# First expert's token numbers ahead of the others in a hybrid encoder layer with a mixture of experts

**Trace summary.** How to read it: one execution, slowest core, us unless ns; L and a number is a source line. 1 busy time by engine, 2 the same in 40 slices (tenths; PEclk the granted TensorE clock), 3 DMA queues, 4 the chain that set the end, 5 groups by cost and what they waited for, 6 DMA issues and landing times.

```text
span 748.3 us, 12069 instructions
## 1 busy us (share of the span) xinstructions
PE 723.0 (97%) x4424; PEld 625.6 (84%) x4425; DVE 420.6 (56%) x729; ACT 323.7 (43%) x593; POOL 138.2 (18%) x170
## 2 busy tenths in 40 slices
PE   6999999999999997999999999999999999999996
PEld 4987778788788857999988988999999999848885
DVE  6867987894654487324452342444454445467664
ACT  6508659573502134324341331444444334476243
POOL 5466105050001012000000000000000000035320
PEclk9999999999999998999999999999999999999999
DMA  9909914403124188778997595799999999464212
GB/s 307 290 5 338 268 45 153 169 1 121 76 112 170 57 283 264 272 263 312 372 351 246 214 367 195 289 336 356 358 337 334 328 337 369 155 199 134 100 41 85
DMA packets 78162, 168.59 MB, mean 225 GB/s; under 512 B 7581, under 2 KB 19305, under 8 KB 78122
## 3 DMA queue, kind: packets, MB, share of 16 engines
q1 hardware_dynamic: 70128, 141.53, 54.0%
q0 software_dynamic: 4448, 14.62, 6.2%
q10 hardware_dynamic: 3546, 11.91, 4.1%
HBM read 143.99 MB, written 24.05 MB: 225 GB/s over the span
## 4 chain that ended last, share of the span: by engine, by line
PE 94%; issue 2%; DVE 2%; ACT 1%; DMA 0%; POOLq 0%; POOL 0%; DVEq 0%; ACTq 0%
PE bank L745 34%; PE bank L958 33%; PE bank L733 5%; PE bank L967 4%; PE bank L969 4%; PE bank L968 4%; PE bank L878 3%; PE bank L725 3%; PE bank L936 2%; PE bank L979 1%; PE bank L976 1%; DVE regX_r L1582 1%; PE bank L717 1%; ACT regN L1248 0%; DVE regN L1461 0%
## 5 line engine op out<-in xcount | busy, mean ns | idle before, releaser
L745 PE MATMUL bank<-ring_r,regT_r 128*128 128x512 f32 (+1 forms) x648 | 161.7, 384 | 0.0
L745 PEld LDWEIGHTS bank<-ring_r,regT_r 128*128 128x128 f32 x648 | 118.0, 188 | 24.9 <-issue 2.0
L958 PE MATMUL bank<-regT,ring 128*128 128x128 f32 (+1 forms) x1024 | 126.3, 285 | 3.6 <-issue 3.6
L958 PEld LDWEIGHTS bank<-regT,ring 128*128 128x128 f32 x1024 | 124.3, 195 | 6.0 <-issue 5.7
L958 PE MATMUL bank<-regN,ring 128*128 128x128 f32 (+1 forms) x1024 | 123.2, 281 | 0.1
L958 PEld LDWEIGHTS bank<-regN,ring 128*128 128x128 f32 x1024 | 122.1, 191 | 1.1 <-issue 0.5
L643 POOL DMA_INDIRECT regT<-n_scratch,idsi x15 | 13.8, 918 | 296.3 <-PEq L925 203.3
L745 PE MATMUL bank<-regT_r,ring_r 128*128 128x256 f32 (+1 forms) x256 | 65.4, 344 | 1.8 <-POOL ring_r L608 1.7
L1787 DVE TENSOR_TENSOR regR<-regR,bank 128x256 f32<-128x256 f32 x32 | 13.5, 422 | 91.7 <-ACT regR L1291 91.4
L1291 ACT ACTIVATE regR<-bank 128x320 f32<-128x320 f32 x32 | 13.8, 431 | 95.2 <-PE bank L958 95.2
L745 PEld LDWEIGHTS bank<-regT_r,ring_r 128*128 128x128 f32 x256 | 45.4, 195 | 7.3 <-DVE h_r L1467 1.9
(11 more groups left out here) (321 smaller groups left out, 1243.3 us busy)
## 6 DMA issues: line engine op xcount, KB each, us to landing
ring<-in_w_exp_down SPq DMA_DIRECT2D x16, 2048.0 KB, 16.1
ring<-in_w_exp_gate SPq DMA_DIRECT2D x16, 2048.0 KB, 9.2
ring<-in_w_exp_up SPq DMA_DIRECT2D x16, 2048.0 KB, 16.8
ring<-in_w_in SPq DMA_DIRECT2D x3, 2048.0 KB, 12.2
y_scratch<-zeros SPq DMA_DIRECT2D x4, 1408.0 KB, 12.7
y_scratch<-regN ACTq DMA_DIRECT2D x11, 384.0 KB
h<-in_x_sample SPq DMA_DIRECT2D x8, 512.0 KB, 10.4
y_scratch<-zeros SPq DMA_DIRECT2D x4, 1024.0 KB, 11.5
```

Of the source, the lines that this page charges most:

```text
L745: q = nc.tensor.matmul(out, a[i], b[j], start=(k == n == 0), stop=(k == len(terms) - 1 and n == 2))
L958: q = nc.tensor.matmul(bank[b][:, col:col + n], slot3(s)[:, k, f * P:(f + 1) * P], moe["xT", par][:, k, 0:n], start=(k == 0), stop=(k == K ...
```

**Timings so far.**

| what | value |
|---|---|
| median of the runs | 749.79 us |
| the profiled execution's span | 748.3 us |
| TensorE busy (matmul) | 723.0 us, 97% |
| VectorE busy | 420.6 us, 56% |
| ScalarE busy | 323.7 us, 43% |
| GpSimd busy | 138.2 us, 18% |
| HBM traffic over the span | 225 GB/s |
| "rank" products | 272.2 to 273.0 us |
| one-hot rows over slots, 128x960 on VectorE, L1682 | 1.16 and 1.15 us |
| one embedding product, four matmuls, L878 | 1.8 us (two together 3.63 us) |

**Task.**

```python
def hierarchical_moe(n, w_rg, b_rg, w_re, b_re, w1, w3, w2):
    t = n.reshape(bsz * s, d)
    g_prob = softmax(t @ w_rg + b_rg)                    # 4 groups
    g_top, g_idx = lax.top_k(g_prob, 1)
    e_logits = (t @ w_re + b_re).reshape(-1, 4, 4)       # 4 experts in a group
    e_logits = take_along_axis(e_logits, g_idx[:, :, None], axis=1)[:, 0]
    e_top, e_idx = lax.top_k(softmax(e_logits), 2)
    weights = g_top * (e_top / sum(e_top))
    for e in range(16):                                  # gate is 0 for experts not chosen
        hdn = silu(t @ w1[e]) * (t @ w3[e])              # 1024 -> 512
        out = out + gate[:, e:e + 1] * (hdn @ w2[e])     # 512 -> 1024
# then, with per-layer input embeddings p:
h = h + sigmoid(rms_norm(h) @ w_ple_gate) * (p @ w_ple_proj)
```

**Change tried.** The first expert's list of tokens is made by itself. VectorE builds a one-hot array for expert 0 alone (`first_place`), TensorE multiplies it with the token numbers (12 small matmuls) between the embedding products pp40 and pp41, and VectorE sums and casts the result into column 0 of the lists, all ahead of the one-hot rows of the other experts. GpSimd starts the first expert's two gathers on it. `all_ids` stands as before, for the other 15 experts' lists, but one embedding product (pp50) is now ahead of it. The counts go into the table straight after "rank", with a signal of their own (`counted`), and TensorE and GpSimd wait for that instead of `routed`; TensorE waits for the cleared banks as well. Three small clearings go from VectorE to GpSimd's start. The two exponentials on ScalarE stand behind the drains of the first expert's transposes instead of among those of the embeddings.

```diff
+            nc.gpsimd.memset(table[:], 0).then_inc(table_clear, 1)
+            nc.gpsimd.memset(idsi[:, NE:NE + 1], 0).then_inc(table_clear, 1)
+            nc.gpsimd.memset(idsi2[:, NE:NE + 1], 0).then_inc(table_clear, 1)
...
-            pool.wait_ge(ids_ready, 1)
-            pool.sem_inc(gather_go, 1)
-            for r in range(2):
+            for r, (there, value) in enumerate(((first_ids, 1), (ids_ready, 1))):
+                pool.wait_ge(there, value)
+                pool.sem_inc(gather_go, 1)
                 nc.gpsimd.indirect_dma_start(moe["xg", r][:, :], None, n2_dram, ...)
-                if r == 0:
-                    pool.wait_ge(ids_ready, 2)
-                    pool.sem_inc(gather_go, 1)
+                pool.wait_ge(there, value + 1)
+                pool.sem_inc(gather_go, 1)
                 nc.gpsimd.indirect_dma_start(moe["xg2", r][:, :], None, n2_dram, ...)
-            pool.wait_ge(routed, 1)
+            pool.wait_ge(counted, 1)
...
             embed(4, 0, w_pp_early)
+            wait_drained(pe, "pT00")
+            pe.wait_ge(first_onehot, 1)
+            for out, part in ((bank[5][:, 4 * NE:4 * NE + 2], slice(0, P)), (bank[5][0:CAP2, 4 * NE + 2:4 * NE + 4], slice(P, CAP))):
+                for t in range(NT):
+                    q = nc.tensor.matmul(out, first_place[:, t, part], tokid[:, t, :], start=(t == 0), stop=(t == NT - 1))
+            q.then_inc(first_full, 1)
             wait_drained(pe, f"route{NT - 1}")
             embed(4, 1, w_pp_early)
+            wait_drained(pe, "pp31")
+            embed(5, 0, w_pp_early)
...
-            wait_drained(pe, "pT00")
             all_ids()
-            wait_drained(pe, "pp31")
-            embed(5, 0, w_pp_early)
...
-            pe.wait_ge(routed, 1)
+            pe.wait_ge(counted, 1)
+            pe.wait_ge(banks_cleared, 5)
...
-            for name in early_pp[:3]:
+            for name in early_pp:
                 drain(name, pp_sb[2 * int(name[2]) + int(name[3])])
+            for part in range(3):
+                turned(part, 0, 0, bank[(7, 4, 6)[part]])
             act.wait_ge(route_max, 1)
             nc.scalar.activation(gexp, gsh, ACT.Exp).then_inc(route_exp, 1)
             nc.scalar.activation(xe, m2, ACT.Exp).then_inc(route_exp, 1)
-            for name in early_pp[3:]:
-                drain(name, pp_sb[2 * int(name[2]) + int(name[3])])
-            for part in range(3):
-                turned(part, 0, 0, bank[(7, 4, 6)[part]])
...
+            V.scalar_tensor_tensor(out=first_pick, in0=ranks[:, :, 0], scalar=1.0, in1=choseb[:]..., op0=ALU.add, op1=ALU.mult).then_inc(first_picked, 1)
+            dve.wait_ge(first_picked, 1)
+            V.scalar_tensor_tensor(out=first_place, in0=iota[:].unsqueeze(1).to_broadcast([P, NT, CAP]), scalar=1.0,
+                                   in1=first_pick.unsqueeze(2).to_broadcast([P, NT, CAP]), op0=ALU.add, op1=ALU.is_equal).then_inc(first_onehot, 1)
             post(V.tensor_tensor(picks[0], oh1, ranks, ALU.mult))
             link(V.tensor_tensor(picks[1], oh2, ranks, ALU.mult))
             post(V.tensor_reduce(place[0], picks[0], AX.X, ALU.add))
             link(V.tensor_reduce(place[1], picks[1], AX.X, ALU.add))
+            dve.wait_ge(first_full, 1)
+            V.tensor_reduce(idsf[:, 0, 0:1], ...).then_inc(first_sum, 1)
+            V.tensor_reduce(idsf[0:CAP2, 1, 0:1], ...).then_inc(first_sum, 1)
+            dve.wait_ge(table_clear, 3)
+            dve.wait_ge(first_sum, 1)
+            V.tensor_copy(idsi[:, 0:1], idsf[:, 0, 0:1]).then_inc(first_ids, 1)
+            dve.wait_ge(first_sum, 2)
+            V.tensor_copy(idsi2[:, 0:1], idsf[0:CAP2, 1, 0:1]).then_inc(first_ids, 1)
...
+            V.tensor_copy(table[:, T_COUNT:T_COUNT + NE], ps("rank")[:, NT * NE:(NT + 1) * NE]).then_inc(counted, 1)
...
             for b in range(4):
-                post(V.memset(bank[b][:, :]..., 0.0))
+                V.memset(bank[b][:, :]..., 0.0).then_inc(banks_cleared, 1)
             post(V.memset(bank[5][0:CAP2, 4 * NE:], 0.0))
-            post(V.memset(bank[5][CAP2:2 * CAP2, 2 * NE:], 0.0))
-            post(V.memset(table[:], 0))
-            post(V.memset(idsi[:, NE:NE + 1], 0))
-            post(V.memset(idsi2[:, NE:NE + 1], 0))
+            V.memset(bank[5][CAP2:2 * CAP2, 2 * NE:], 0.0).then_inc(banks_cleared, 1)
...
-            post(V.tensor_copy(table[:, T_COUNT:T_COUNT + NE], nexp))
```

More of the change, by code:

```diff
@@ L253, in hybrid_encoder_kernel @@
         slots_ready = sem("slots_ready")
+        table_clear, counted, banks_cleared = sem("table_clear"), sem("counted"), sem("banks_cleared")
+        first_picked, first_onehot, first_full = sem("first_picked"), sem("first_onehot"), sem("first_full")
+        first_sum, first_ids = sem("first_sum"), sem("first_ids")
         ids_sum, ramp_ready = sem("ids_sum"), sem("ramp_ready")
@@ L403, in hybrid_encoder_kernel @@
         choseb = sb("choseb", [P, NT * NE], BF16)
+        first_pick = tiny(NT)
+        first_place = regR[:, 1664:1664 + NT * CAP // 2].bitcast(BF16).rearrange("p (i s) -> p i s", i=NT)
         nexp, over, incl, excl, base = (tiny(NE) for _ in range(5))
@@ L676, in _ @@
                 gather(r % 2, idsi[:, r:r + 1], idsi2[:, r:r + 1], count)
+            pool.wait_ge(routed, 1)
             more = pool.value_load(table[0:1, T_NUM:T_NUM + 1], min_val=0, max_val=MAX_OVER)
@@ L1069, in _ @@
                 main_round(i, 1, False)
+            pe.wait_ge(routed, 1)
             more = pe.value_load(table[0:1, T_NUM:T_NUM + 1], min_val=0, max_val=MAX_OVER)
@@ L1676, in _ @@
             ranks = ps("rank")[:, 0:NT * NE].rearrange("p (i e) -> p i e", i=NT)
+            V.scalar_tensor_tensor(out=first_pick, in0=ranks[:, :, 0], scalar=1.0, in1=choseb[:].rearrange("p (i e) -> p i e", i=NT)[:, :, 0],
+                                   op0=ALU.add, op1=ALU.mult).then_inc(first_picked, 1)
+            dve.wait_ge(first_picked, 1)
+            V.scalar_tensor_tensor(out=first_place, in0=iota[:].unsqueeze(1).to_broadcast([P, NT, CAP]), scalar=1.0,
+                                   in1=first_pick.unsqueeze(2).to_broadcast([P, NT, CAP]), op0=ALU.add, op1=ALU.is_equal).then_inc(first_onehot, 1)
             post(V.tensor_tensor(picks[0], oh1, ranks, ALU.mult))
@@ L1680, in _ @@
             link(V.tensor_reduce(place[1], picks[1], AX.X, ALU.add))
+            dve.wait_ge(first_full, 1)
+            V.tensor_reduce(idsf[:, 0, 0:1], bank[5][:, 4 * NE:4 * NE + 2], AX.X, ALU.add).then_inc(first_sum, 1)
+            V.tensor_reduce(idsf[0:CAP2, 1, 0:1], bank[5][0:CAP2, 4 * NE + 2:4 * NE + 4], AX.X, ALU.add).then_inc(first_sum, 1)
+            dve.wait_ge(table_clear, 3)
[3 more added lines that the diff above has]
+            V.tensor_copy(idsi2[:, 0:1], idsf[0:CAP2, 1, 0:1]).then_inc(first_ids, 1)
             for a in range(2):
@@ L1687, in _ @@
             link(V.tensor_copy(rank, ranks))
+            V.tensor_copy(table[:, T_COUNT:T_COUNT + NE], ps("rank")[:, NT * NE:(NT + 1) * NE]).then_inc(counted, 1)
             V.tensor_copy(nexp, ps("rank")[:, NT * NE:(NT + 1) * NE]).then_inc(dve_drained, 1)
             dve.wait_ge(ids_full, 1)
-            V.tensor_reduce(idsf[:, 0, :], bank[5][:, 0:2 * NE].rearrange("p (e u) -> p e u", u=2), AX.X, ALU.add).then_inc(ids_sum, 1)
-            V.tensor_reduce(idsf[0:CAP2, 1, :], bank[5][0:CAP2, 2 * NE:4 * NE].rearrange("p (e u) -> p e u", u=2),
+            V.tensor_reduce(idsf[:, 0, 1:NE], bank[5][:, 2:2 * NE].rearrange("p (e u) -> p e u", u=2), AX.X, ALU.add).then_inc(ids_sum, 1)
+            V.tensor_reduce(idsf[0:CAP2, 1, 1:NE], bank[5][0:CAP2, 2 * NE + 2:4 * NE].rearrange("p (e u) -> p e u", u=2),
                             AX.X, ALU.add).then_inc(ids_sum, 1)
             dve.wait_ge(ids_sum, 1)
-            V.tensor_copy(idsi[:, 0:NE], idsf[:, 0, :]).then_inc(ids_ready, 1)
+            V.tensor_copy(idsi[:, 1:NE], idsf[:, 0, 1:NE]).then_inc(ids_ready, 1)
             dve.wait_ge(ids_sum, 2)
-            V.tensor_copy(idsi2[:, 0:NE], idsf[0:CAP2, 1, :]).then_inc(ids_ready, 1)
+            V.tensor_copy(idsi2[:, 1:NE], idsf[0:CAP2, 1, 1:NE]).then_inc(ids_ready, 1)
             post(V.tensor_tensor(m1g, m1g, gflat, ALU.mult))
@@ L1725, in _ @@
             for b in range(4):
-                post(V.memset(bank[b][:, :].rearrange("p (f s) -> p f s", f=2)[:, :, CLASSES[0]:CAP], 0.0))
+                V.memset(bank[b][:, :].rearrange("p (f s) -> p f s", f=2)[:, :, CLASSES[0]:CAP], 0.0).then_inc(banks_cleared, 1)
             post(V.memset(bank[5][0:CAP2, 4 * NE:], 0.0))
-            post(V.memset(bank[5][CAP2:2 * CAP2, 2 * NE:], 0.0))
-            post(V.memset(table[:], 0))
-            post(V.memset(idsi[:, NE:NE + 1], 0))
-            post(V.memset(idsi2[:, NE:NE + 1], 0))
+            V.memset(bank[5][CAP2:2 * CAP2, 2 * NE:], 0.0).then_inc(banks_cleared, 1)
             post(V.memset(base, 1.0))
```

**Outcome.** Change in run time: -0.25%.

The changed kernel takes 748.7 us (median of 13 runs, 745.32 to 749.95), against 749.8 us (748.93 to 752.16) for the kernel before, run beside it. The ratio is 0.9975, with a 95% interval of 0.9965 to 0.9986: about 1.9 us faster by the ratio, where 5 us were forecast. The time lies above the forecast's range of 743.3 to 748.0 us.

A forecast was written before the change was run, and what follows sets the result against it. TensorE, busy 97% of the span, was taken to set the time. Savings of 1.9 us (rows), 0.9 us (counts) and 2.8 us (clock) sum to 5.6 us, against some 0.5 us of hold-up: 744.8 us expected, between 743.3 and 748.0.

The forecast's parts named there:

- the seam between the routing and the first expert's round: Between the last embedding product and the first expert's round, where TensorE stands still: 5.6 us saved in sum.
- the clock as staying up: First round's first 64 products: with the gap closed, TensorE's clock most likely stays at full speed, saving 2.8 us.
- The early list: Wait for the gathered rows (2.57 us): first list cast about 275.6 us, rows there at 281.5 us, removing about 1.9 us.
- The early counts: Wait of 1.28 us ahead of the first hidden product: counts in registers early remove most of it, say 0.9 us.
- The later chain of VectorE and ScalarE: First round: VectorE's chain about 2.1 us later, ScalarE's casts too; the hidden split may hold TensorE some 0.5 us, once.
- Later stretches: Rounds after the first: bound by TensorE, they keep the gain; no loss was put on them.
- a clock that falls anyway: Case for the first round: TensorE's clock falls despite the change, leaving about 747 us; no chance given.

**Why the prediction was wrong.**

The forecast was 744.8 us (743.3 to 748.0), the measured time 748.7 us. The direction was right and the size was not: 5.6 us were expected at the seam between the routing and the first expert's round, less 0.5 us, and the changed kernel's trace has 2.6 us there.

**The main cause: TensorE's clock still fell at the first round.** The forecast took the gap in TensorE's work as closed and the clock as staying up, worth 9.98 - 7.15 = 2.8 us. This is the step that failed. In the changed kernel's trace the clock was at half for 3.4 us, from about 286.4 us, and the first 64 products of the round took 9.03 us; 0.95 us was gained, 1.9 us less than forecast. Nor was the gap closed: between 282.2 and 285.94 us TensorE had 1.21 us of standstill, then 1.7 us of transposes and again 0.86 us of standstill, and the clock fell 0.5 us later. What the clock is worth here, other traces show. In two kernels that differ from the changed one only in a signal that VectorE waits for, or in an extra gather, with waits for the rows of 0.76 and 1.06 us, it did not fall and the products took 7.40 us. With five idle matmuls put into TensorE's first wait and four into the second, the clock was 1.00 all through the seam, the products took 7.40 us, and the ratio to the kernel before went from 0.9975 to 0.9949, which is 1.9 us. The traces of the two kernels put 1.3 us of that at the seam. That the idle matmuls were what held the clock is likely but not shown, as it also stayed up in two of four traces without them, and a kernel without them, in which VectorE's one-hot products were held back, reached ratio 0.9953. The fastest of the changed kernel's 13 runs, at 745.32 us, has the highest mean clock, 0.996, where the others have 0.988 to 0.992. The forecast's 744.8 us is thus near the changed kernel's luckiest run and not its median. But that mean runs over the whole execution and doesn't say at which place the clock stayed up. The Trainium skill (TensorE: Matmul & The Clock Gate, What's actually happening) says that the number of slowed matmuls at a kernel's start differs from run to run of one kernel. At the start the traces here agree, with half rate until 19.1 us in the kernel before and until 20.0 us in the changed one, whose start is nearly the same; at the seam there is one trace of each kernel, and nearly alike kernels had 0 or 3.4 us at half clock.

**The early list was worth 0.8 us, not 1.9 us.** The forecast carried 5.94 us from the cast of the list to the first transpose over from the kernel before. The cast came when it was forecast (2.54 us after the "rank" products, which number the tokens; forecast 2.6 us), but the first transpose followed 7.08 us later. GpSimd needed 2.56 us to issue the gather instead of 1.25 us, because VectorE builds the other lists' one-hot rows, 128x960 from two tensors in SBUF, at just that time. With these two products started 0.5 us after the gather, it took 1.25 us, while the weights' transfers ran at full load (395 GB/s); with an extra gather made 11 us ahead it still took 2.27 us, so it isn't slow for being the first. In the kernel before, the gathers inside the rounds took 0.90 to 0.96 us each, with DMA shares of up to 1.05 and VectorE nearly idle. The Trainium skill (SBUF — State Buffer, Who interferes with whom) states that a VectorE instruction with two SBUF inputs contends with a GpSimd instruction that reads SBUF. The runs agree in part, for a gather, which reads its list from there: the gathers of over 2 us began while such an instruction of 1.14 to 1.28 us was running, but a gather took 0.91 us beside such ones of 0.26 to 0.28 us. In the kernel before the gather came behind the one-hot products; moved forward, it came beside them. Removing that obstacle alone brought nothing at the seam of its profiled run (12.14 us from "rank" to the round, as against 12.15 us), because the delayed lists then held TensorE.

**The early counts were sized rightly.** 0.9 us was forecast for the counts that no longer wait for the planning chain; in the trace of the changed kernel the wait went from 1.28 to 0.43 us. Alone, on the kernel before, they gave ratio 0.999 (0.9981 to 0.9999), or 0.7 us, and 0.6 us in the trace.

**The later chain of VectorE and ScalarE was sized rightly, and cost less than was put on it.** Counted from the end of "rank" it came 1.85 to 2.0 us later, where 2.1 us were forecast. The forecast put 0.5 us of lost time on it. TensorE took 0.18 us of wait ahead of the second round instead of 0.06 us.

**Later stretches were taken to keep the gain, and they do not keep all.** Through the rounds 0.3 us went, and from the last 64 hidden products to the end the changed kernel's trace takes 108.28 us where it took 107.66 us. After the rounds TensorE waits 0.7 us for the experts' results (L1886), which it did not in the kernel before, though the clock fell on embedding products in both. Those 0.6 us come from one pair of traces and are not a fixed cost: with the nine idle matmuls the same stretch took 107.5 us.

The forecast also named the time for a clock that falls anyway, about 747 us (its terms give 747.5 us). That was too low as well: the list gave 1.1 us less and the later stretches took 0.9 us, against which the clock gave 0.95 us and the later chain took hardly anything of its 0.5 us.

So of 1.9 us by the ratio, the traces give 0.8 for the list, 0.85 for the counts and 0.95 for a shorter time at half clock, less 0.3 in the rounds and 0.6 at the end: 1.7 us. The 0.8 us by which the changed kernel's execution was late ahead of the seam are left out of this. What stays open is how often the clock falls at this seam, as a profile shows one execution at a time, and whether idle matmuls keep it from falling.

**What to carry to other kernels.**

Where TensorE stands at half clock behind a gap, shortening the gap does not by itself bring the clock back. Here it still fell behind waits of 1.21 and 0.86 us, and among nearly alike kernels it fell in some traces and not in others, so count that term with a chance. A few idle matmuls sized to the waits may be worth a trial: 9 gave ratio 0.9949 (0.9931 to 0.9966), while 18 gave 0.9969 (0.9958 to 0.9981) and began the next stage 1.95 us later. Before an operation of GpSimd is moved forward, see what VectorE does at its new time; a duration taken from its old place may double. And compare two traces from a common point near the change, since the two traces were 0.75 us apart ahead of it here.

**What the runs showed of the hardware.**

- Issuing a gather of 128 rows took GpSimd 0.90 to 0.96 us in the rounds, 1.25 us as the first expert's in the kernel before, and 2.08 to 2.56 us when a VectorE operation on two tensors in SBUF, of 1.14 to 1.16 us, was running as it began. A gather of 32 rows beside one of 1.28 us took 2.03 us. Gathers that began 0.50 and 0.02 us ahead of such an operation took 1.25 and 0.88 us. Full DMA load did not lengthen it (0.92 us at 401 GB/s).
- A signal placed behind a gather in GpSimd's queue was given before the gather was issued: VectorE went on at 276.37 us, and the gather took from 276.57 to 278.65 us.
- The low level of TensorE's clock lasted 3.4 us or 6.8 us at this seam where it came at all. In the kernels with the whole change it was 3.4 us or nothing; with 2.6 to 2.7 us of first wait (kernel before, and that kernel with the early counts alone) 6.8 us in both traces.
- The granted clock of a trace need not show all slow matmuls: from 14.6 to 20.0 us in the changed kernel it reads 1.00, while matmuls of 256 columns took 0.41 us each, as at 0.50 in the kernel before, and 0.28 us from 20.5 us on.
